# A float32 copy and a float32 product for the scatter of a mixture-of-experts pair, norm rows by SyncE, one expert matrix earlier

### What does this kernel compute?

```python
def moe_ffn(x, router_w, router_bias, w1, w3, w2, sw1, sw3, sw2):
    ...
    shared = (jax.nn.silu(xf @ sw1) * (xf @ sw3)) @ sw2
    s = jax.nn.sigmoid(jnp.matmul(xf, router_w, preferred_element_type=jnp.float32))
    ...
    gates = sel / jnp.sum(sel, axis=-1, keepdims=True) * ROUTED_SCALE
    routed = grouped_experts(xf, eidx, gates, w1, w3, w2)   # per expert: y = (silu(x w1) * (x w3)) w2 * gate, added to its tokens
    return (shared + routed).reshape(bsz, s_len, d)

    for i in range(DEPTH):
        ...
        x = layer_norm(ALPHA * x + h, ln1_g[i], ln1_b[i])
        m = moe_ffn(x, ...)
        x = layer_norm(ALPHA * x + m, ln2_g[i], ln2_b[i])
        e_i = rms_norm(p[i] @ ple_w_proj[i], ple_norm_g[i])
        x = x + jax.nn.sigmoid(x @ ple_w_gate[i]) * e_i
```

### What does the change do?

- ScalarE's copy of banks 4 and 5 becomes plain float32 (y_pair); y_hi, y_lo and VectorE's subtraction are gone, and selT is float32 too.
- The scatter has one float32 product for each row tile and half, four a pair instead of eight. Both halves go to banks 6 and 7 in turn. In the pairs of octets 1 to 6, and in the last of octet 0, the first half stands between the gate and the linear product as before, and the second half after the transposes, ahead of the down product, in the place of a wait for VectorE's additions. The other pairs keep both halves after the linear product, into banks 6, 7 and 0, 1.
- The two rows of the second norm are loaded by SyncE, ahead of the first ple_w_gate matrix, and no longer by GpSimd behind the last expert's down matrix.
- Expert 10's down matrix goes into the buffers extra_w2, where expert 4's was, and is issued after the down matrices of experts 8 and 9; expert 14's takes the ring place that this leaves.

```diff
--- before.py
+++ after.py
@@ -135,15 +135,14 @@
 
 
         qkT_at = nc.sbuf_base - 17 * SEQ * 4
-        y_hi = nc.alloc_sbuf_tensor_at("y_hi", [P, D], F32R, offset=qkT_at)
-        y_lo = nc.alloc_sbuf_tensor_at("y_lo", [P, D], F32R, offset=qkT_at + 4 * D)
+        y_pair = nc.alloc_sbuf_tensor_at("y_pair", [P, D], F32, offset=qkT_at)
         x_lo = nc.alloc_sbuf_tensor_at("x_lo", [P, NT, D], F32R, offset=qkT_at + 8 * D)
         hT = qkT[:, 16, :].rearrange("p (f n) -> p f n", f=2)
         roped = sb("roped", NT, 2048)
         roped_at = nc.sbuf_base - NT * 2048 * 4
 
 
-        selT = nc.alloc_sbuf_tensor_at("selT", [P, 2, P], F32R, offset=roped_at + 4 * 1024)
+        selT = nc.alloc_sbuf_tensor_at("selT", [P, 2, P], F32, offset=roped_at + 4 * 1024)
         sel = nc.alloc_sbuf_tensor_at("sel", [P, NT, 8 * TILE_SLOTS], F32R, offset=roped_at + 4 * (2048 + 384))
         sel_bf = nc.alloc_sbuf_tensor_at("sel_bf", [P, 4, NT, SLOTS], BF16, offset=roped_at + 4 * (1024 + 2 * P))
         pT = sb("pT", 2, 1024)
@@ -307,7 +306,7 @@
             signals = not (parts == "expert" and e >= UNROLL and e % 2)
             early = ffn and e == EARLY + 1
             total[k % RING] += 16 * ((1 if ffn else len(parts)) if signals or early or e == NE - 1 else 0)
-            down_total[k % RING] += 32 if parts == "expert" and e >= NE - 2 else 16 if ffn and signals else 0
+            down_total[k % RING] += 32 if parts == "expert" and e >= NE - 2 else 16 if ffn and (signals or e == NEXT_EARLY + 1) else 0
             w1_total[k % RING] += 16 if ffn and (signals or early or e == NEXT_EARLY + 1) else 0
             loaded.append(total[k % RING])
             w1_loaded_at.append(w1_total[k % RING])
@@ -431,7 +430,11 @@
                 sp.wait_ge(sem("y_begun"), NT * (L + 1))
                 sp.dma_start(extra_w1, a["exp_w1"][L, RING].rearrange("(p c) f -> p c f", c=DC)).then_inc(sem("extra_loaded"), 16)
                 sp.dma_start(extra_w3, a["exp_w3"][L, RING].rearrange("(p c) f -> p c f", c=DC)).then_inc(sem("extra_loaded"), 16)
-                rows_f = a["exp_w2"][L, RING].rearrange("(p f) n -> p f n", f=2)
+                extra_down_load(L, RING)
+
+            def extra_down_load(L, e):
+
+                rows_f = a["exp_w2"][L, e].rearrange("(p f) n -> p f n", f=2)
                 for f in range(2):
                     if f:
                         sp.wait_ge(sem("shared_h"), NT * (L + 1))
@@ -506,13 +509,18 @@
                                 sp.dma_start(two_slots(s, UP_N, 2 * UP_N), a["exp_w3"][L, two].rearrange("e (p c) f -> p e (c f)", c=DC))\
                                   .then_inc(w_loaded[s], 16)
                             sp.wait_ge(sem("exp_down"), i * 2 + (L * PAIRS + u // 2 - 1))
-                            if isinstance(i, int) and e == RING:
+                            if isinstance(i, int) and e in (RING, AGAIN, NEXT_EARLY):
                                 sp.dma_start(ring[:, (s + 1) % RING, DOWN0:DOWN0 + 2 * D], a["exp_w2"][L, e + 1].rearrange(rows_of, c=2))\
                                   .then_inc(down_loaded[s], 16)
+                                if e == AGAIN:
+                                    sp.dma_start(ring[:, s, DOWN0:DOWN0 + 2 * D], a["exp_w2"][L, NEXT_EARLY].rearrange(rows_of, c=2))\
+                                      .then_inc(down_loaded[(s + 1) % RING], 16)
                                 return
                             if not halves:
                                 sp.dma_start(two_slots(s, DOWN0, DOWN0 + 2 * D), a["exp_w2"][L, two].rearrange("e (p c) f -> p e (c f)", c=2))\
                                   .then_inc(down_loaded[s], 16)
+                                if isinstance(i, int) and e == EARLY:
+                                    extra_down_load(L, AGAIN)
                                 return
                             for half in range(2):
                                 cols = slice(half * PIECE, (half + 1) * PIECE)
@@ -545,6 +553,12 @@
                         continue
                     if k == e0 + 2:
                         shared_load(L)
+                    if k == e0 + NE + 1:
+
+                        sp.wait_ge(sem("exp_up"), L * PAIRS + PAIRS - 4)
+                        sp.wait_ge(sem("gb_used"), NT * (3 * L + 1))
+                        for n, row in enumerate(("ln2_g", "ln2_b")):
+                            sp.dma_start(gb_row[:, n, :], a[row][L].partition_broadcast(P)).then_inc(sem("ln2_loaded"), 16)
                     if k >= RING:
 
                         sp.wait_ge(*release_value(items[k - RING][1]))
@@ -672,9 +686,6 @@
                 pool.partition_all_reduce(over_all, over_row, P, bass.bass_isa.ReduceOp.max).then_inc(sem("place_all"), 1)
 
                 pool.wait_ge(sem("exp_up"), L * PAIRS + PAIRS - 4)
-                last = expert_item[L] + NE - 1
-                pool.wait_ge(down_loaded[last % RING], down_loaded_at[last])
-                load_rows(L, 1)
                 load_rows(L, 2)
 
         @block.tensor
@@ -1170,7 +1181,7 @@
                                             gates_bf[:, t, :, 2 * m + b], start=True, stop=True)
                     ins.then_inc(sem("selT_tp"), 1)
 
-                def exp_up(m, o, odd, u, par, first, scatter_inside=False, gather_inside=False):
+                def exp_up(m, o, odd, u, par, first, scatter_half=False, gather_inside=False):
 
                     if not first:
 
@@ -1180,14 +1191,13 @@
                     views = [ffn_views((ks + 1 + 2 * par + b) % RING) for b in range(2)]
                     if m == RING // 2:
                         views[0] = (extra_w1, extra_w3)
-                        pe.wait_ge(sem("extra_loaded"), 112 * L + 96)
+                        pe.wait_ge(sem("extra_loaded"), 176 * L + 96)
                     if m == AGAIN // 2:
                         views[0] = (extra_w1, views[0][1])
-                        pe.wait_ge(sem("extra_loaded"), 112 * (L + 1))
+                        pe.wait_ge(sem("extra_loaded"), 176 * (L + 1))
                     for w in range(2):
-                        if w == 1 and scatter_inside:
-                            for half in range(2):
-                                scatter(m - 1, half, 1 - par, (4 + 2 * half, 5 + 2 * half))
+                        if w == 1 and scatter_half:
+                            scatter(m - 1, 0, 1 - par)
                         if w == 1 and gather_inside:
                             gather(1, 1)
                         if w == 1 and PAIRS - 8 <= m < PAIRS - 4:
@@ -1231,20 +1241,23 @@
                     for b in range(2 if m < 2 else 1):
                         k = ks + 1 + 2 * par + b
                         pe.wait_ge(down_loaded[k % RING], 16 * (m // 2) + (16 if by_half else 0) + down_loaded_at[k])
+                    if m == NEXT_EARLY // 2:
+                        k = ks + 1 + NEXT_EARLY + 1
+                        pe.wait_ge(down_loaded[k % RING], down_loaded_at[k])
                     pe.wait_ge(sem("hT_copied"), m + (M0 + 1))
                     if not first:
-                        pe.wait_ge(sem("y_split"), m + M0)
+                        pe.wait_ge(sem("y_copied"), m + M0)
                     views = [ffn_views((ks + 1 + 2 * par + b) % RING)[2] for b in range(2)]
 
                     def down_rows(b, f, half):
-                        if m == RING // 2 and b == 0:
+                        if m in (RING // 2, AGAIN // 2) and b == 0:
                             return extra_w2[f][half]
                         return views[b][:, f, half * PIECE:(half + 1) * PIECE]
 
                     for half in range(2):
                         if half and by_half:
-                            k = ks + 2 + 2 * par
-                            pe.wait_ge(down_loaded[k % RING], 32 + down_loaded_at[k])
+                            k = ks + NE
+                            pe.wait_ge(down_loaded[k % RING], down_loaded_at[k])
                         for f in range(2):
                             for b in range(2):
                                 for t in range(NT):
@@ -1259,20 +1272,20 @@
                 def tile_rows(t):
                     return slice(t * SLOTS, (t + 1) * SLOTS)
 
-                def scatter(m, half, par, banks):
+                def scatter(m, half, par, bank=6):
 
                     if half == 0:
-                        pe.wait_ge(sem("y_split"), m + (M0 + 1))
+                        pe.wait_ge(sem("y_copied"), m + (M0 + 1))
+                    if bank == 0:
                         if m == PAIRS - 5:
                             pe.wait_ge(sem("pT_done"), L + 1)
-                        if m + M0 > 0:
-
-                            pe.wait_ge(sem("y_added"), 2 * m + 2 * M0)
-                    for part in (y_hi, y_lo):
-                        for t in range(NT):
-                            ins = pe.matmul(ps[:, banks[t], :], selT[tile_rows(t), par, :],
```

(95 more changed lines are left out.)

### What does the profiler show before the change?

The page is one execution under the profiler, slowest core; times in us unless marked ns, Lnnn a source line. Parts: engine busy times, 40 slices in busy tenths (PEclk is TensorE's granted clock), DMA queues, the critical chain, the costliest instruction groups (busy, mean ns, idle before and its releaser), DMA issues.

```text
span 1361.7 us, 23152 instructions
## 1 busy us (share of the span) xinstructions
PE 1302.9 (96%) x9746; PEld 761.4 (56%) x9746; DVE 471.5 (35%) x795; ACT 310.9 (23%) x746; POOL 83.1 (6%) x97
## 2 busy tenths in 40 slices
PE   8999999999999999998999999999999999999988
PEld 4555665555555555554498467655555555555543
DVE  1484633323233233323401146232332323322254
ACT  1244422121221211121210224222222122121112
POOL 2443100000000000000100021000000000000000
PEclk9999999999999999999999999999999999999999
DMA  9820689999999999999654427899999999999991
GB/s 301 304 96 32 251 318 411 399 421 420 421 421 420 420 421 420 421 420 388 215 193 159 189 84 276 322 413 393 423 421 421 421 420 421 420 421 421 420 353 62
DMA packets 82079, 462.01 MB, mean 339 GB/s; under 512 B 6848, under 2 KB 7072, under 8 KB 33344
## 3 DMA queue, kind: packets, MB, share of 16 engines
q1 hardware_dynamic: 79392, 452.06, 82.2%
q0 software_dynamic: 2592, 8.53, 2.1%
HBM read 459.52 MB, written 1.05 MB: 338 GB/s over the span
## 4 chain that ended last, share of the span: by engine, by line
PE 84%; DMA 9%; DVE 2%; issue 2%; ACT 2%; POOL 0%; SPq 0%; DVEq 0%
PE ps L1216 31%; PE ps L1253 14%; DMA ring<-in_exp_w_dram 7%; PE ps L1154 5%; PE ps L1273 4%; PE ps L1397 4%; PE ps L872 4%; PE ps L1051 3%; PE ps L976 3%; PE ps L1123 2%; PE ps L1075 2%; PE ps L1226 2%; ACT qkT L1610 1%; DMA gb_row<-in_ln_b_dram 1%; PE ps L1036 1%
## 5 line engine op out<-in xcount | busy, mean ns | idle before, releaser
L1253 PE MATMUL ps<-ring,qkT 128*32 128x512 f32 x2016 | 233.0, 594 | 29.3 <-ACT qkT L1610 26.2
L2107 DVE TENSOR_TENSOR y_lo<-ps,y_hi 128x1024 fp32r<-128x1024 f32 x62 | 75.9, 1225 | 327.4 <-ACT y_hi L1629 327.4
L2102 DVE TENSOR_TENSOR o_tok<-ps,o_tok 128x1024 f32<-128x1024 f32 x124 | 146.0, 1219 | 93.5 <-PE ps L1273 93.5
L1253 PEld LDWEIGHTS ps<-ring,qkT 128*32 128x32 f32 x2016 | 71.0, 109 | 135.1 <-issue 134.2
L1604 ACT ACTIVATE roped<-ps 128x256 f32<-128x256 f32 x64 | 24.7, 386 | 460.2 <-PE ps L1216 460.2
L1216 PE MATMUL ps<-ring,xT 128*64 128x256 f32 x1008 | 124.3, 385 | 3.1 <-DMA ring<-in_exp_w_dram 3.0
L1216 PE MATMUL ps<-ring,pT 128*64 128x256 f32 x992 | 124.3, 385 | 1.2 <-DMA ring<-in_exp_w_dram 1.2
L1216 PE MATMUL ps<-ring,proj 128*64 128x256 f32 x1008 | 121.6, 379 | 1.1 <-DMA ring<-in_exp_w_dram 1.1
L1216 PE MATMUL ps<-ring,gb_row 128*64 128x256 f32 x992 | 121.4, 379 | 0.0
L1629 ACT ACTIVATE y_hi<-ps 128x1024 fp32r<-128x1024 f32 x62 | 63.5, 1025 | 177.8 <-PE ps L1253 177.8
L1216 PEld LDWEIGHTS ps<-ring,xT 128*64 128x64 f32 x1008 | 69.6, 136 | 61.7 <-issue 31.8
(11 more groups left out here) (301 smaller groups left out, 1471.5 us busy)
## 6 DMA issues: line engine op xcount, KB each, us to landing
ring<-in_exp_w_dram SPq DMA_DIRECT2D x162, 2048.0 KB, 19.4
ring<-in_exp_w_dram SPq DMA_DIRECT2D x48, 1024.0 KB, 8.4
ring<-in_od_w_in_dram SPq DMA_DIRECT2D x6, 2048.0 KB, 9.4
ring<-in_ple_w_gate_dram SPq DMA_DIRECT2D x4, 2048.0 KB, 17.0
ring<-in_ev_w_in_dram SPq DMA_DIRECT2D x3, 2048.0 KB, 20.2
ring<-in_ev_w_o_dram SPq DMA_DIRECT2D x2, 2048.0 KB, 9.8
x_tok<-in_exp_w_dram SPq DMA_DIRECT2D x4, 1024.0 KB, 7.8
ring<-in_exp_w_dram SPq DMA_DIRECT2D x8, 512.0 KB, 17.7
```

Of the source, the lines that this page charges most:

```text
L1253: ins = pe.matmul(ps[q:q + TILE_SLOTS, 4 + half, :], hT[:, f, h0:h0 + TILE_SLOTS], down_rows(b, f, half), start=(f == 0), stop=(f == 1))
L2102: dve.tensor_tensor(ys, ps[:, b0:b0 + 2, :], ys, ALU.add).then_inc(sem("y_added"), 1)
L2107: dve.tensor_tensor(y_lo[:, :], ps[:, 4:6, :].rearrange("p b n -> p (b n)"), y_hi[:, :], ALU.subtract)\
```

### How long did it take before?

| what | value |
|---|---|
| time, median of 3 runs | 1360.9 us (1360.01 to 1361.29) |
| profiled execution: its own time, span | 1363.5 us, 1361.7 us |
| PE matmul busy | 1302.9 us, 96% |
| DVE busy | 471.5 us, 35% |
| ACT busy | 310.9 us, 23% |
| chain that ended last, by engine | PE 84%, DMA 9%, DVE 2%, issue 2%, ACT 2% |
| y_lo subtraction, L2107 | 62 of 1225 ns, 75.9 us |
| y_hi copy, L1629 | 62 of 1025 ns, 63.5 us |
| scatter products, L1273, those with y_hi | 248 of 442 ns, 55.3 us |
| down products, L1253 | 2016 of 594 ns, 233.0 us |
| DMA in all | 462.01 MB, mean 339 GB/s |

### What was expected?

TensorE's chain was taken as the bound: 17 us over 50 inner pairs plus 8 over twelve others, less 3.6 of norm waits and 4.8 of weight waits, about +17 us, gave 1378 us, range 1365 to 1396.

### Did it help?

The kernel now needs 1.4% more time.

The changed kernel takes 1380.93 us (median of 4 runs, 1378.98 to 1384.58), beside 1361.1 us for the kernel before. The ratio is 1.0144, with a 95% interval of 1.0132 to 1.0157: it is slower by 1.4%, about 20 us, where 17 were forecast.

The account below looks back on a forecast made before the run.

Parts of the forecast that it names:

- TensorE runs back to back, so that what a pair gains or loses reaches the end: Middle of a layer: TensorE at 14.16 us a pair, waiting 2.4 us for weights over 420 us; changes reach the end nearly whole.
- the subtraction which goes is off the path: Expert pairs: VectorE's subtraction, 1.2 us a pair, stands beside the gate product, off TensorE's path.
- four float32 products cost 1.8 us, about 2.0 with a second start: Scatter: four float32 products, eight records, take 1.8 us, about 2.0 with a second start, against 1.13 before.
- the two row tiles run side by side in float32 too: Scatter: condition for the 1.8 us; if the row tiles don't run side by side in float32, the kernel is far slower.
- the second half fills the 0.50 us in which TensorE waits for ScalarE's copy of the transposed h: Inner pairs, ahead of the down product: the scatter's second half fills TensorE's 0.50 us wait for ScalarE.
- a pair in the middle grows by 0.2 to 0.5 us, say 0.35, and the other twelve by 0.7: Expert pairs: 50 inner pairs grow by 0.35 us each, 17 us; twelve without the gap by 0.7, 8 us.
- the last scatter of a layer changes little: End of each layer: the last scatter changes little, since VectorE's additions behind it are serial.
- the norm rows save 3.6 us: Second norm: its rows come early, so 3.6 us of waiting in two layers go.
- the waits for weights, 4.8 us, go: Both layers: weight waits, 2.4 us each, go as slower TensorE gives loads time; expert 10's early matrix brings no more.

### Why was the prediction right?

The main cause: TensorE's chain bounds the 64 expert pairs, and a float32 product takes about four steps of the array where a float32r product takes one, so half as many products made the scatter longer: 2.12 us a pair instead of 1.13. Of the added 0.99 us, about half went into a gap in which TensorE had waited, and a pair in the middle of a layer went from 14.16 to 14.58 us. With the copy, the scatter and its order changed and the old loads kept, the kernel takes 1380.8 us, the same as with the whole change (1380.9). With the whole change but the copy and the selection matrix as float32r, so the same four products in one record each (this leaves out the low part of the results), it takes 1350.8 us.

- That TensorE runs back to back, so that what a pair gains or loses reaches the end: right. Before, from 220 to 640 us, TensorE waited 2.4 us for weights. With the changed loads alone the kernel takes 1355.2 us, and the new scatter on top of them adds 25.7 us; by the pair it is 50 x 0.42 + 12 x 0.79 = 30.5 us, less the 5.0 us of weight waits that vanish, 25.5.
- That the subtraction which goes is off the path: in the middle of a layer the traces agree. VectorE's busy time fell from 471.5 to 398.4 us, and the idle time of TensorE in such a pair was, before, only one wait for ScalarE. In the last pair of each layer the subtraction was on the path: TensorE waited for it 1.5 us in both layers together, which is gone after. The subtraction was not taken out by itself.
- That four float32 products cost 1.8 us, about 2.0 with a second start: 1.92 us together, 2 x 1.06 = 2.12 apart, against 1.13 for the eight of before. The price was read from the down product's float32 rows of the same 512 columns (3.64 us for 32 records, four side by side: 0.455 us a record), and it needed that the two row tiles run side by side in float32 too. They do: four pairs of records at 0.455 us are 1.8, and one record after another the eight would take 3.6. The four steps come out of the same rows. The eight float32r products of before, two side by side, are four steps, and they took 1.13 us; one float32 product on each row tile takes 1.06, nearly as long as those four, and one float32r product on each takes 0.43, so that three further steps are 0.21 us each. The Trainium skill says in "FP8 and Floating Point Precision", section "TensorE Precision Notes", that true FP32 takes four passes through the array; the trace agrees.
- That the second half fills the 0.50 us in which TensorE waits for ScalarE's copy of the transposed h: right. These waits fell from 26.2 us in 52 to 1.0 us in 2. With both float32 halves left at the old place, between the gate and the linear product, a pair takes 14.95 us and the kernel 1397.6, so the move saves 0.37 us a pair and 17 us in all.
- That a pair in the middle grows by 0.2 to 0.5 us, say 0.35, and the other twelve by 0.7: 0.42 and 0.79. The terms were 17 and 8 us, and by the pair they are 21 and 9.5.
- That the last scatter of a layer changes little: right. From the start of the first layer's last down product to its second norm it was 9.91 us before, without the norm's wait for its rows, and 9.62 after.
- That the norm rows save 3.6 us: the mechanism was right, the size too small. Where the old scatter stays, the changed loads make the kernel 5.7 us faster. While VectorE waited for the rows TensorE stood idle too, and after it the granted clock fell to 0.66, over 650 to 655 us in the first layer and over 1325 to 1330 us in the second; the next 16 products took 1.5 and 1.1 us longer. With the rows there in time they took 7.10 us in both layers. That makes 6.2 us in place of 3.6. The Trainium skill describes the two levels of the clock in "TensorE: Matmul & The Clock Gate", section "What's actually happening"; the trace agrees, with single products of 592 ns and, at worst, 1190 ns.
- That the waits for weights, 4.8 us, go: 5.4 us went. But the early matrix of expert 10 was not what took them: with the changed loads and the old scatter 5.0 us were left. With the new scatter and the old loads none were left, so it was the slower TensorE.
- The gains are not a sum of independent parts. The loads alone give -5.7 us and the scatter alone +19.8, which would make +14; together they give +19.8, because a TensorE that falls behind the loads removes the waits for weights and for the norm rows by itself. The prediction took the waits from the kernel before and the whole growth of the pair, so it was right to subtract both: 30.5 - 5.4 - 6.2 = 18.9 us, against 20 measured and 17 forecast. That the number came so close is in part luck. The growth was 30.5 us where 25 were forecast and the savings 11.6 where 8.4 were, and the two misses nearly cancel.

### What carries over to other kernels?

Count the steps of the array, not the products: one float32 product in place of two float32r ones halves the instructions and doubles the work of TensorE (1.06 us a half of the scatter, where half of the 1.13 us of before is 0.56), and the freed engine was not the one that set the end. Work that has to be added goes into a wait that exists: moving half of the scatter ahead of the down product paid back 17 us. The old float32r products with their second half moved there were not run, so what the move alone would give is open. And where TensorE (14.16 us a pair) and the loads (14.9 us) are this close, a gain in one shows only until the other takes over, so changes that touch both are to be measured together before their gains are added up.

### What did the runs show of the hardware that was not expected?

- A 2.2 us wait of VectorE in front of the norm cost 1.5 us more, behind it, through TensorE's clock: 16 products took 8.61 us instead of 7.10. A short idle stretch ahead of dense products can have a price that no wait in the trace shows.
- The expert weights come at 421 GB/s from 400 to 460 us in the kernels before and after, with both float32 halves at the old place, and with the one-record products; the DMA's busy share and rate didn't tell which side was the bound. The 6.29 MB of a pair take 14.9 us at this rate, so at 14.16 and 14.58 us a pair TensorE was faster than the loads and lived on what the ring had ahead. The time from issue to landing of a 2 MB load shows how much of that is left. In the kernel before it grew from 11.4 us (250 to 310 us) to 25.5 (490 to 550 us), and only behind 500 us did TensorE wait for weights in the first layer's pairs. After, it grew only from 11.3 to 18.2 us, and no such wait came. With pairs of 14.95 us it stayed between 9.7 and 12.6. With the one-record products it reached 25.8 us at 370 to 430 us, stayed at 23.6 to 25.8, and there the loads were the bound.
